# Hybrid decoder step: a state-space scan shared 19 to 13, its table fetched in halves, convolution blocks between the sample outputs

**Profile.** The page is one execution under the profiler, slowest core; times in us unless marked ns, Lnnn a source line. Parts: engine busy times, 40 slices in busy tenths (PEclk is TensorE's granted clock), DMA queues, the critical chain, the costliest instruction groups (busy, mean ns, idle before and its releaser), DMA issues.

```text
span 1140.3 us, 20056 instructions; the slowest of 8 cores (1125.7 to 1140.3 us)
## 1 busy us (share of the span) xinstructions
PE 1015.4 (89%) x8312; PEld 976.0 (86%) x8312; DVE 820.1 (72%) x1156; ACT 486.5 (43%) x717; POOL 377.1 (33%) x307
## 2 busy tenths in 40 slices
PE   4682989999789899999898988999989998999996
PEld 3572989999689899889898988999978886999996
DVE  7998832355989879797979697764446655799664
ACT  5460462234433445353544445353112232666552
POOL 6970910022594656463636461241200000000000
PEclk9886999999899999999999999999979998999987
DMA  7007114210213131312222222211982312677620
GB/s 205 1 23 176 41 64 162 75 43 32 74 38 112 37 112 37 111 47 102 74 75 74 75 75 103 106 38 37 306 267 75 112 38 91 258 254 251 254 75 24
DMA packets 19674, 118.47 MB, mean 104 GB/s; under 512 B 3040, under 2 KB 4960, under 8 KB 6528
## 3 DMA queue, kind: packets, MB, share of 16 engines
q1 hardware_dynamic: 17328, 109.62, 28.1%
q0 software_dynamic: 1104, 6.52, 1.7%
q10 hardware_dynamic: 1152, 1.05, 0.6%
HBM read 114.50 MB, written 2.68 MB: 103 GB/s over the span
## 4 chain that ended last, share of the span: by engine, by line
PE 47%; DVE 16%; issue 10%; DMA 5%; POOL 4%; ACT 2%; DVEq 0%; POOLq 0%; ACTq 0%
PE PS L2758 10%; DVE WL L2005 5%; PE PS L2461 5%; PE PS L2464 5%; PE PS L2462 5%; DVE H L2082 4%; PE PS L2759 4%; PE PS L2633 3%; DMA SMASK<-c_smask 3%; POOL S L1554 2%; DVE BOP L2066 2%; PE PS L2675 2%; DMA RAW<-w_split 2%; PE PS L2715 2%; PE PS L2513 1%
## 5 line engine op out<-in xcount | busy, mean ns | idle before, releaser
L2513 PE MATMUL PS<-XBH,WH 128*128 128x322 f32 x448 | 141.8, 316 | 12.8 <-DVE HR L2062 7.5
L2495 PE MATMUL PS<-BOP,WH 128*128 128x322 f32 x392 | 124.9, 319 | 30.9 <-DVE H L2082 24.2
L2514 PE MATMUL PS<-XBL,WH 128*128 128x322 f32 x448 | 140.7, 314 | 0.0
L2515 PE MATMUL PS<-XBH,WL 128*128 128x322 f32 x448 | 140.6, 314 | 0.0
L2497 PE MATMUL PS<-BOP,WL 128*128 128x322 f32 x392 | 123.0, 314 | 0.0
L2496 PE MATMUL PS<-BOP,WH 128*128 128x322 f32 x392 | 122.6, 313 | 0.0
L2495 PEld LDWEIGHTS PS<-BOP,WH 128*128 128x128 f32 x392 | 75.0, 191 | 37.1 <-issue 37.1
L2513 PEld LDWEIGHTS PS<-XBH,WH 128*128 128x128 f32 x448 | 86.0, 192 | 15.0 <-DVE WL L2005 8.4
L2005 DVE TENSOR_TENSOR WL<-RAW,WH 128x1024 fp32r<-128x1024 f32 x60 | 91.1, 1524 | 3.3 <-ACT WH L1694 3.3
L1694 ACT ACTIVATE WH<-RAW 128x1024 fp32r<-128x1024 f32 x60 | 62.9, 1049 | 55.6 <-PE PS L2497 34.2
L2514 PEld LDWEIGHTS PS<-XBL,WH 128*128 128x128 f32 x448 | 86.3, 193 | 0.0
(11 more groups left out here) (434 smaller groups left out, 2831.7 us busy)
## 6 DMA issues: line engine op xcount, KB each, us to landing
RAW<-w_split SPq DMA_DIRECT2D x46, 1024.0 KB, 4.8
RAW<-w_whole SPq DMA_DIRECT2D x26, 1024.0 KB, 6.1
RING<-w_whole SPq DMA_DIRECT2D x22, 1024.0 KB, 5.3
U<-x_turned SPq DMA_DIRECT2D x4, 1040.0 KB, 13.6
H<-x_cols SPq DMA_DIRECT2D x1, 2576.0 KB, 10.8
MASK<-c_mask POOLq DMA_DIRECT2D x1, 1728.0 KB, 13.1
KC<-cache_k POOLq DMA_DIRECT2D x1, 1152.0 KB, 20.3
VCACHE<-cache_v POOLq DMA_DIRECT2D x1, 1152.0 KB, 26.9
```

The costliest lines, as they stand in the source:

```text
L2495: mm(out, wh[:, at], bh[:, k], start=(k == 0 and p not in ONTO[DOWN]), stop=False, skip_group_check=True)
L2513: mm(out, wh[:, at], bh[:, k], start=(k == 0 and p not in ONTO[UP]), stop=False, skip_group_check=True)
L2514: mm(out, wh[:, at], bl[:, k], start=False, stop=False, skip_group_check=True)
L2515: ins = mm(out, wl[:, at], bh[:, k], start=False, stop=(k == KT // 2 - 1), skip_group_check=True)
```

**Starting point.**

- time, median of 3 runs: 1138.6 us (1138.52 to 1140.56)
- the profiled execution's own time: 1142.11 us
- its span (slowest core): 1140.3 us
- busy share of the span: TensorE / VectorE / ScalarE / GpSimd: 89% / 72% / 43% / 33%
- first gate multiplication begins: 157.67 us

**Task.**

```python
def s5_mixer(u, h0_re, h0_im, ...):
    dt = exp(log_dt); lam = exp((a_re + 1j*a_im) * dt)      # 64 groups x 64 states
    bb = ((lam - 1) / a) * b                                # complex, 16 channels a group
    x  = einsum('ntgc,gpc->ntgp', ug, bb)
    if h0 is not None: x[:, 0] += lam * h0
    h  = associative_scan(h[t] = lam * h[t-1] + x[t])
    y  = real(einsum('ntgp,gcp->ntgc', h, c)) + d * u
    y  = gelu(y)
    z  = y @ w_glu
    return z[..., :D] * sigmoid(z[..., D:]), h[:, -1]
```

**Modification.** GpSimd takes 13 of the 32 scan columns instead of 9, so VectorE takes 19 instead of 23. The scan's small table `lam` is made by ScalarE instead of VectorE, and the state sent through the samples is formed by GpSimd behind its scan instead of by VectorE ahead of it. The kernels of T are written out and fetched in two halves, each with a semaphore of its own: the first half's 8 copies all from SyncE's queue, the second half's from SyncE's and ScalarE's. The second half's write stands behind the first half's copies on SyncE. The correction table and its temporary move from PSUM banks 6 and 7 to banks 4 and 5, and ScalarE copies the table there. The output blocks use the bank pairs 0, 2 and 6 instead of 0, 2 and 4. TensorE does the convolution blocks 0 and 1 between the two halves of the sample outputs, and block 2 behind the states of block 0. The gate multiplication waits for output block 5 to be placed.

```diff
-T_IN = 16 * 2 * L
+T_IN = 16 * L
+Y_BANK = (0, 2, 6)
-SCAN_POOL = 9
+SCAN_POOL = 13
-        self.fix_ps = m.ps[:, 7, 0:(SEG - 1) * 4 * (NSEG - 1)]...
-        self.pt_ps = m.ps[:, 6, :]...
+        self.fix_ps = m.ps[:, 5, 0:(SEG - 1) * 4 * (NSEG - 1)]...
+        self.pt_ps = m.ps[:, 4, :]...
-        bank = 2 * (k % SLOTS)
+        bank = Y_BANK[k % SLOTS]
...
-    def copy_t(queue, t):
-        for b in range(2):
-            dst = s.t[GC * t:GC * t + GC, b, :, t:L]...
-            queue.dma_start(dst, kd[:, :, b, 0:KROW * (L - t)]...).then_inc(f.t_in, 16)
+    def copy_t(queue, b, t):
+        dst = s.t[GC * t:GC * t + GC, b, :, t:L]...
+        queue.dma_start(dst, kd[:, :, b, 0:KROW * (L - t)]...).then_inc(f.t_in[b], 16)
...  # SyncE
-        sp.wait_ge(f.k_kept, 4)
-        sp.dma_start(kd..., s.ksb[:]...).then_inc(f.k_written, 16)
-        sp.wait_ge(f.t_zero, 4)
-        sp.wait_ge(f.k_written, 16)
-        for t in range(0, L, 2):
-            copy_t(sp, t)
+        for b in range(2):
+            sp.wait_ge(f.k_kept, 2 * b + 2)
+            sp.dma_start(kd...[:, b], s.ksb[:, b]...).then_inc(f.k_written, 16)
+            sp.wait_ge(f.t_zero, 2 * b + 2)
+            sp.wait_ge(f.k_written, 16 * b + 16)
+            for t in range(0, L, b + 1):
+                copy_t(sp, b, t)
         sp.wait_ge(f.lf_made, 1)
-        sp.wait_ge(f.t_in, T_IN)
+        for b in range(2):
+            sp.wait_ge(f.t_in[b], T_IN)
...  # GpSimd, behind its scan
+        pool.wait_ge(f.rs_ready, 1)
+        tmp = s.rt[:, 0:2, 0:2 * NQ]...
+        for x in range(2):
+            ins = nc.gpsimd.tensor_tensor(tmp[:, x], s.h0[:], bc(s.pw[:, x, 4, :], 1, 2), ALU.mult)
+        step(ins)
+        nc.gpsimd.tensor_tensor(s.stmp[:, 0], tmp[:, 0, 0], tmp[:, 1, 1], ALU.subtract)
+        nc.gpsimd.tensor_tensor(s.stmp[:, 1], tmp[:, 0, 1], tmp[:, 1, 0], ALU.add).then_inc(f.s_state, 1)
         pool.wait_ge(f.moved, 1)
-        pool.wait_ge(f.k_written, 16)
+        pool.wait_ge(f.k_written, 32)
...  # ScalarE
+        for i in range(2):
+            nc.scalar.activation(s.lam[:, 0, i], s.pw[:, 0, 8, :], ACT.Copy)
+        nc.scalar.activation(s.lam[:, 1, 0], s.pw[:, 1, 8, :], ACT.Copy)
+        nc.scalar.activation(s.lam[:, 1, 1], s.pw[:, 1, 8, :], ACT.Copy, scale=-1.0).then_inc(f.lam_made, 1)
...
+        act.wait_ge(f.k_kept, 4)
+        act.wait_ge(f.lf_made, 1)
+        nc.scalar.activation(s.pt_ps, s.pt[:], ACT.Copy).then_inc(f.tables, 1)
         act.wait_ge(f.t_zero, 4)
-        act.wait_ge(f.k_written, 16)
+        act.wait_ge(f.k_written, 32)
         for t in range(1, L, 2):
-            copy_t(act, t)
+            copy_t(act, 1, t)
...  # VectorE: move_samples() and the four writes of lam are gone
-        dve.wait_ge(f.ys_kept, 1)
-        step(nc.vector.tensor_copy(s.pt_ps, s.pt[:]))
+        dve.wait_ge(f.tables, 4)
...  # TensorE: sample outputs
-        pe.wait_ge(f.t_in, T_IN)
         for k in range(KT):
+            if k == 0:
+                pe.wait_ge(f.t_in[0], T_IN)
+            elif k == KT // 2:
+                pe.wait_ge(f.k_kept, 4)
+                pe.wait_ge(f.local, 1)
+                take_u(0)
+                take_u(1)
+                pe.wait_ge(f.t_in[1], T_IN)
...
-        pe.wait_ge(f.k_kept, 4)
-        pe.wait_ge(f.local, 1)
-        for k in range(3):
-            take_u(k)
...
         take_states(0)
+        pe.wait_ge(f.ys_kept, 1)
+        take_u(2)
         take_states(1)
...  # gate
+        pe.wait_ge(self.scan.placed, 6)
```

More of the change, by code:

```diff
@@ L207, in __init__ @@
         self.fix_tmp = at("FIX", [128, SEG - 1, 4, NSEG - 1], F32, RAW_AT + 8192)
-        self.fix_ps = m.ps[:, 7, 0:(SEG - 1) * 4 * (NSEG - 1)].rearrange("p (i q s) -> p i q s", i=SEG - 1, q=4)
-        self.pt_ps = m.ps[:, 6, :].rearrange("p (a i q) -> p a i q", a=2, q=NQ)
+        self.fix_ps = m.ps[:, 5, 0:(SEG - 1) * 4 * (NSEG - 1)].rearrange("p (i q s) -> p i q s", i=SEG - 1, q=4)
+        self.pt_ps = m.ps[:, 4, :].rearrange("p (a i q) -> p a i q", a=2, q=NQ)
         self.h0 = at("H0", [128, 2, NQ], F32, SMALL_AT + 1824)
@@ L261, in __init__ @@
             sig(n) for n in ("step_v", "act_v", "c_kept", "params", "pw_made", "tables", "g_kept", "dgm_made"))
-        self.local, self.k_written, self.t_in = (sig(n) for n in ("local", "k_written", "t_in"))
-        self.squared, self.summed, self.root, self.u_made, self.u_pool, self.u_zero, self.b_zero = (
-            sig(n) for n in ("squared", "summed", "root", "u_made", "u_pool", "u_zero", "b_zero"))
+        self.local, self.k_written = (sig(n) for n in ("local", "k_written"))
+        self.t_in = [sig(f"t_in{b}") for b in range(2)]
+        self.squared, self.summed, self.root, self.u_made, self.u_pool, self.zeros = (
+            sig(n) for n in ("squared", "summed", "root", "u_made", "u_pool", "zeros"))
         self.parts_kept, self.norms = (sig(n) for n in ("parts_kept", "norms"))
@@ L318, in s5_phase @@
     kd = a["k_dram"]
-    def copy_t(queue, t):
-        for b in range(2):
-            dst = s.t[GC * t:GC * t + GC, b, :, t:L].rearrange("p x t m c -> p x (t m c)")
-            queue.dma_start(dst, kd[:, :, b, 0:KROW * (L - t)].rearrange("x c n -> c x n")).then_inc(f.t_in, 16)
+    def copy_t(queue, b, t):
+        dst = s.t[GC * t:GC * t + GC, b, :, t:L].rearrange("p x t m c -> p x (t m c)")
+        queue.dma_start(dst, kd[:, :, b, 0:KROW * (L - t)].rearrange("x c n -> c x n")).then_inc(f.t_in[b], 16)
     def bank4(lo, n):
@@ L474, in _ @@
         sp.dma_start(m.gain[:, 0:6, :], a["gains"]).then_inc(f.misc_in, 16)
-        sp.wait_ge(f.k_kept, 4)
-        sp.dma_start(kd.rearrange("x c b n -> (x c) b n"), s.ksb[:].rearrange("p b t m c -> p b (t m c)")).then_inc(f.k_written, 16)
-        sp.wait_ge(f.t_zero, 4)
-        sp.wait_ge(f.k_written, 16)
-        for t in range(0, L, 2):
-            copy_t(sp, t)
+        for b in range(2):
+            sp.wait_ge(f.k_kept, 2 * b + 2)
+            sp.dma_start(kd.rearrange("x c b n -> (x c) b n")[:, b], s.ksb[:, b].rearrange("p t m c -> p (t m c)")).then_inc(f.k_written, 16)
+            sp.wait_ge(f.t_zero, 2 * b + 2)
+            sp.wait_ge(f.k_written, 16 * b + 16)
+            for t in range(0, L, b + 1):
+                copy_t(sp, b, t)
         sp.wait_ge(f.lf_made, 1)
-        sp.wait_ge(f.t_in, T_IN)
+        for b in range(2):
+            sp.wait_ge(f.t_in[b], T_IN)
         sp.dma_start(m.h[:], a["x_cols"]).then_inc(f.cols_in, 16)
@@ L497, in _ @@
         step = Chain(pool, f.step_p)
-        nc.gpsimd.memset(s.u2[:, G * UC:G * UC + 32], 0.0).then_inc(f.u_zero, 1)
-        nc.gpsimd.memset(s.bblk[:], 0.0).then_inc(f.b_zero, 1)
+        nc.gpsimd.memset(s.u2[:, G * UC:G * UC + 32], 0.0).then_inc(f.zeros, 1)
+        nc.gpsimd.memset(s.bblk[:], 0.0).then_inc(f.zeros, 1)
         pool.wait_ge(f.pw_made, 1)
@@ L542, in _ @@
         nc.gpsimd.tensor_tensor(*last, ALU.add).then_inc(f.local_pool, 1)
+        pool.wait_ge(f.rs_ready, 1)
+        tmp = s.rt[:, 0:2, 0:2 * NQ].rearrange("p x (i q) -> p x i q", i=2)
+        for x in range(2):
[3 more added lines that the diff above has]
+        nc.gpsimd.tensor_tensor(s.stmp[:, 1], tmp[:, 0, 1], tmp[:, 1, 0], ALU.add).then_inc(f.s_state, 1)
         pool.wait_ge(f.moved, 1)
-        pool.wait_ge(f.k_written, 16)
+        pool.wait_ge(f.k_written, 32)
         for n, k in enumerate(FIX_POOL):
@@ L584, in spread_b @@
         def spread_b(r):
-            act.wait_ge(f.b_zero, 1)
+            act.wait_ge(f.zeros, 2)
             half = slice(64 * r, 64 * r + 64)
@@ L626, in _ @@
         act.wait_ge(f.inc_done, NQ)
-        act.wait_ge(f.u_zero, 1)
+        act.wait_ge(f.zeros, 1)
         for b in range(4):
@@ L655, in gelu @@
             for r in range(2):
-                nc.scalar.activation(y_view(k, r), ps[:, 2 * (k % SLOTS) + r, :].rearrange("p (x t c) -> p x t c", x=4, c=GC),
+                nc.scalar.activation(y_view(k, r), ps[:, Y_BANK[k % SLOTS] + r, :].rearrange("p (x t c) -> p x t c", x=4, c=GC),
                                      ACT.Gelu_apprx_tanh).then_inc(f.gelu, 1)
@@ L793, in root_sums @@
             dve.wait_ge(f.rs_ready, 1)
[L795 to L803, removed]
         for ch in range(8):
@@ L811, in _ @@
             make_e(ch)
[L812 to L816, removed]
         dve.wait_ge(f.c_kept, 1)
@@ L976, in take_u @@
                 g = 8 * k + j
-                mm = nc.tensor.matmul(ps[:, 2 * (k % SLOTS) + j % 2, 128 * (j // 2):128 * (j // 2) + 128], s.u2_of(g, 0, NCH), s.t_of(g),
+                mm = nc.tensor.matmul(ps[:, Y_BANK[k % SLOTS] + j % 2, 128 * (j // 2):128 * (j // 2) + 128], s.u2_of(g, 0, NCH), s.t_of(g),
                                       start=(j < 2), stop=False)
@@ L980, in take_u @@
                 mm.then_inc(f.t_read, 1)
-        pe.wait_ge(f.u_zero, 1)
+        pe.wait_ge(f.zeros, 1)
         pe.wait_ge(f.misc_in, 48)
@@ L1024, in take_states @@
                         half, q = slice(64 * r, 64 * r + 64), 4 * k + x
```

(2 more changed lines are left out.)

**Forecast.** Scan and table paths meet ahead of the dense TensorE stream; the later counts. The table path was taken to bind: 1.75 + 5 + about 1 = 8 us, reaching the end nearly whole, hence 1130.6 us, range 1126.0 to 1136.0 us.

**Outcome.** Run time went down by 0.67%.

The kernel went from 1138.6 to 1131.96 us; the ratio is 0.9933, with a 95% interval of 0.9911 to 0.9955, which is 5 to 10 us, 7.6 in the middle. The ratio leaves out executions in which the cores of one die ran long at a lower clock, such as one of 1149.94 us among the five of the changed kernel. The profiled execution has a span of 1130.3 us against 1140.3 us.

A forecast was written before the change was run, and what follows sets the result against it.

The forecast's parts named there:

- two terms: In the table path's sum: 1.75 us from half the sample blocks done early, and about 1 us from an earlier table.
- a third: In the table path's sum: 5 us from two of three convolution blocks moving into TensorE's earlier wait.
- The scan's path: State-space stage, VectorE and GpSimd: carry begins about 7 us earlier; with corrections not awaiting sample outputs, gains more than 7 us.
- The table's arrival: Table T reaching TensorE, before at 100.1 us: taken as unchanged or up to 2 us earlier.
- The sample blocks and the turning: TensorE: half of 3.51 us of sample blocks done early, 1.75 us; the turning's 4.94 us of issue idling stays.
- The moved blocks: TensorE: two of three convolution blocks move into the earlier wait, two thirds of 7.4 us: 5 us.
- the predicted 8 us: Table path's total gain, 1.75 + 5 + about 1 us; smaller than the scan path's gain, so it binds.

**Why the prediction was right, and where its steps were wrong.**

The prediction was 1130.6 us with 1126.0 to 1136.0; 1131.96 us was measured. The direction and the size hold; in the sum, two terms were not gained and a third came out otherwise.

**The cause.** The output blocks need two things: TensorE free in front of the first states, and VectorE's first correction. Before, they came nearly together. On the slowest core of the profile, TensorE was free at 122.0 us and the correction ready at 120.8 us, and both hung on the turning of the sample outputs, which ended at 114.7 us: three convolution blocks stood behind it on TensorE, and VectorE stood still for 3.38 us until its outputs were kept. The timeline of the kernel before, slowest core:

```profile
115.03 0.69 DVE L849 COPY PS<-PT 128x512 f32<-128x512 f32 x1 [3.38 <-ACT GS L646]
...
120.18 0.59 DVE L456 TENSOR_TENSOR XS<-XS,PS 128x420 f32<-128x420 f32 x1
...
121.95 3.84 PE L1025 MATMUL PS<-W,XS 64*128 64x128 f32 x64
```

The change moves both. With the two convolution blocks put back in their old place, and all else changed, the kernel took 1139.65 us (ratio to the kernel before 0.9994, interval 0.9977 to 1.0011). With VectorE's corrections made to wait again for the sample outputs, and the blocks moved, it took 1141.1 us (1.0017, 1.0006 to 1.0029). With the blocks moved in the kernel before, and nothing else, 1141.7 us (1.0016, 0.9995 to 1.0036). Each half alone gives nothing that the time shows; together they give 7.6 us.

**The scan's path.** That the carry over the segments would begin about 7 us earlier was right: 99.4 to 91.7 us in the mean of the cores; on the slowest cores 3.6 us of it came from an earlier start of the scan (at least 2.5 were counted) and 3.8 us from a shorter one (4.4 counted). So was that GpSimd, with 13 columns, would end near 91 us: 89.2 us on the slowest core. That this path gains more than the other was right too: the first correction was ready at 109.3 us on the slowest core, ahead of the end of the turning (115.66 us there). What counted on this path was the dropped wait more than the scan: with the wait back the gate came 5.6 us later, but with the scan shared 23 to 9 again the carry came 4.0 us later and the gate only 1.1 us.

**The table's arrival: wrong.** It was taken as unchanged or up to 2 us earlier. The whole table came later, 101.67 against 100.11 us on the slowest cores and 100.4 against 99.6 us in the mean, because the second half came last: its store was issued at 82.61 us, behind the eight copies of the first half on the same queue, although its data lay ready at 76.86 us. The Trainium skill ("DMA: Bandwidth & Descriptors", Issuing engines are not separate DMA queues) says that more issuing engines save only the time of issuing; the trace agrees as far as issuing goes: one queue put out eight copies in 7.39 us, two had put out sixteen in about 9 us.

**The sample blocks and the turning: wrong by 2.75 us.** Half of the sample blocks being done early (1.75 us) and an earlier table (about 1 us) were to end the turning of the sample outputs earlier. Its last multiplication began at 112.9 us in both kernels, as a mean of eight cores. The idling inside it was taken as a constant, 4.94 us on the slowest core, but it took up the gain: 6.25 us after the change. It hangs on the load of the columns, 2.6 MB, issued when the table arrives. With that load issued behind the turning, the last multiplication began at 109.5 us; with the table in one piece the turning began 3 us later than in the changed kernel and its last multiplication still at 112.8 us. So a gain ahead of the turning is lost in it. Nor did the halves bring the stage anything: with the table in one piece the gate came at the same 152.7 us.

**The moved blocks: right in kind, the term differs.** Two convolution blocks of 2.5 us, moved into TensorE's wait for the table, were counted. In fact all three left the place in front of the first states, which began 7.7 us earlier (120.8 to 113.1 us). Some 2.5 us of it went back before the gate, which gained 5.2 us. On the slowest cores 4.2 us went back (from the first states to the gate 35.7 us before, 39.9 us after), and two things make 4.1 us of that: block 2 now stands between the states of block 0 and of block 1 (2.35 us), and the states of block 0 took 3.79 instead of 2.06 us, as TensorE came out of the idling turning at 1.2 GHz. Before, the three convolution blocks stood between the turning and the states, and the 64 multiplications of the first two blocks' states took 3.84 us together.

**What the sum owes to chance.** The stage gives 5.2 us (157.9 to 152.7 us; 4.4 us over cores 4 to 7), the time 7.6 us, with 5.1 as the interval's lower end. Behind the gate, in code that the change does not touch, the two profiled executions differ by another 7.6 us (974.9 and 967.3 us from the gate to the end). That is too much to credit to the change: the profiled execution of the kernel before was a long one, 1142.11 us against a median of 1138.6. Its cores 0 and 1 had a mean clock of 0.939 and 0.941, lower than any core (0.947 and up) in the 40 executions of this kernel behind the ratios of the experiments; in the 142 us from 158 us on they had 0.89, where its other cores had 0.96 to 1.00 and those of the changed kernel 0.98 to 1.00.

Two kernels whose gate came about as early show the smaller gain: with the table in one piece, gate at 152.7 us, the ratio was 0.9955, or 5.1 us, and with the scan shared 23 to 9, gate at 153.8 us, 0.9958, or 4.8 us. So what the stage shows lies within the measured interval, and the rest may be scatter. It may also follow from the earlier gate. Over cores 4 to 7 of all eight profiles, the nine whose gate began before 153 us took 965.8 us from there to the end in the mean, the nine past 157 us 974.2 us; and over the executions behind the ratios the mean clock is 0.961 to 0.963 in the four kernels with the gate at 151.7 to 153.8 us, 0.957 to 0.958 in the four with it at 155.3 to 160.1 us. The two go together; which makes which was not tried and stays open. So the predicted 8 us came out by terms that were partly others: 2.75 us of it were not gained, the moved blocks gave more than their 5 us at the first states, and 5.2 us are shown in the stage. That the total came so near the forecast was in part luck.

**What to carry to other kernels.**

Where two engines' paths meet within a few microseconds, a change to one of them gains nothing until the other moves too; read both arrival times from the trace, and undo each half of a change by itself before crediting either. Idle time that the profile calls issue is not a constant to be carried through a sum: see what large load runs at that moment, and when the engine's instruction packets land. A store queued behind another transfer's copies leaves late however early its data is ready.

**What the runs showed of the hardware that was not expected.**

The idling called issue sits at fixed distances in TensorE's program: in the changed kernel 128 multiplications lie between the two idlings, each with its weight load, so 256 instructions, and in the kernel with the table in one piece 128 again. The Trainium skill ("Runtime: NRT & Kernel Launch", Instruction fetch mechanics) says that an engine's instructions are fetched by DMA in blocks of 256 and that this is mostly hidden. The distance agrees; hidden it was not: 2.54 and 3.71 us while the load of 2.6 MB ran, and one idling of 1.42 us without it.

The DMA records of the trace bear out that the fetch is what waits. On the slowest core of the changed kernel, packets of 16,384 bytes on the queue marked instruction (q8) landed at 86.42, 89.89, 108.13 and 113.60 us. TensorE's four idlings called issue of over 1 us between 71 and 118 us ended at 87.88, 91.33, 109.46 and 115.11 us, 1.3 to 1.5 us behind each. In the kernel before, the packet landed at 111.50 us and the idling of 4.94 us ended at 112.86 us. The packets themselves took 0.9 to 1.1 us. In the longest of the four, 8.93 us while the first half of the table is copied, the packet started only 6.4 us after the idling had begun; what held it up is not in the records. By it TensorE came to that half, which was there at 88.04 us, only at 89.69 us; the second half, at 101.67 us, came last all the same.
